# Expert up weights in one request of 4 MB, sent when the whole slot has been read

## The chip, the cores and the metric

The kernel runs on one core of a Trainium2 chip, as one program. The metric is the device time of one execution in microseconds (us); lower is better. All data are 32-bit floats. Five engines run their own instruction streams and meet at semaphores: TensorE (PE: matmuls, PEld: loading of the stationary operand), VectorE (DVE), ScalarE (ACT), GpSimd (POOL) and SyncE (SP). In this kernel SP computes nothing: it waits for semaphores and issues DMA requests, and 16 DMA engines carry them out.

## The reference, cut to what matters

The program is one inference step of a two-layer decoder for a prompt of 256 tokens and 8 sample tokens. Each layer has a mixer (RWKV-7 in layer 0, gated linear attention in layer 1) beside a cross-attention, and then a mixture of 32 experts. Each token is sent to two of the experts, but the kernel brings the weights of all 32 in from memory in each layer. One expert is:

```python
def run_block(args):
    xb, e = args
    gu = xb @ w_up[e]                                   # w_up[e]: 1024 x 1024, 4 MB
    return (jax.nn.silu(gu[:, :EXPERT_FF]) * gu[:, EXPERT_FF:]) @ w_down[e]   # w_down[e]: 512 x 1024, 2 MB
```

So each expert has 6 MB of weights, which are used once per layer. The change touches only how the 4 MB of `w_up[e]` are brought in.

## The kernel before

**Slots.** There are two slots for expert weights, 0 and 1, each with room for the up weights (eight blocks of 128 x 1024, `wup[j]`) and the down weights (four blocks of 128 x 1024, `wdn[j]`) of one expert. A third set of room (`THIRD`), borrowed from tiles of the mixer, is used once per layer, for expert 2. Expert 0 is read in slot 0 and expert 1 in slot 1 at the head of a layer; from expert 3 on the experts take slot 0 and slot 1 in turn (3 in slot 0, 4 in slot 1, and so on). In memory the up weights of an expert are laid out so that each of the 128 partitions takes 8 rows of 1024 numbers that follow each other, 32 KB, and the half of blocks 0 to 3, or 4 to 7, is 16 KB of these. The down weights are 16 KB for each partition.

**SP's order (line 526 and after).** SP's stream is written out by hand. Before the expert stage it issues the loads of experts 0, 1 and 2. Then `refill(e, j, after)` brings expert `e` into slot `j`, which expert `after` has read: it waits until TensorE has counted four up blocks of `after` on the semaphore `m_up` and issues the first half of the up weights (2 MB), waits for eight blocks and issues the second half, waits until the four down blocks of `after` are counted on `m_down`, and issues the down weights (2 MB). This is done for experts 3 to 31 in each layer, 29 times. All these requests are in one queue, SP's, and SP takes its waits one after the other. At the end of layer 0's experts SP issues loads for layer 1 (`load_w_in`, `load_cache`).

**TensorE's order (line 1436 and after).** `expert(e, ...)` computes the up part of expert `e` in eight steps `k`, one for each block (`up_k`, L1345). Before step 0 it waits for the landing of the first half (`wupa`) and before step 4 for that of the second (`wupb`). After step 1 it gathers the tokens of the next expert (`gather`, L1337), and after step 3 it computes the down part of the expert before (`down`, `down_f`, L1352), which itself waits for that expert's activations and for its down weights. Experts go in quads of four. In the first expert of a quad, after steps 3 to 7, five matmuls (`rows_sum`, L1400 and L1403) add the results of the quad before, and each of them waits for VectorE's addition of the one before it. When the last expert, 31, has its up part, only `down(31)` is left, then the last sums, and then layer 1 (or the last norm and the stores).

**Between the up and the down part** ScalarE takes the tanh (L1530), VectorE forms the product (L1912, L1914) and transposes it (L1916); then the down matmuls can start.

Of the kernel before, what the change touches and what calls it, by code (L numbers as in the profile page):

```python
# [14 lines left out]
KT = D // 128  # L15
# [24 lines left out]
NE = 32  # L40
# [6 lines left out]
UNITS_UP = D // 128  # L47
# [104 lines left out]
def build(nc, A, O, dbg=None):  # L152
    with ExitStack() as ctx:
        s = {n: ctx.enter_context(nc.semaphore(n)) for n in SEMS}
# [11 lines left out]
        wup = [t[:, 0:8192].rearrange("p (k n) -> p k n", k=KT) for t in slot[::-1]]  # L166
# [222 lines left out]
        def load_up_half(sp, e, sl, l, u, sem):  # L389
            ks = slice(u * KT // 2, (u + 1) * KT // 2)  # L390
            sp.dma_start(wup[sl][:, ks, :], A["exp_w_up"][l, bass.ds(e, 1)].rearrange("e (p k) n -> p (e k) n", p=128)[:, ks, :]).then_inc(sem, 16)

        def load_down(sp, e, sl, l, sem):
            w = A["exp_w_down"][l, bass.ds(e, 1)].rearrange("e (p k) n -> p (e k) n", p=128)
            if sl < THIRD:
                sp.dma_start(wdn[sl], w).then_inc(sem, 16)  # L396
            else:
                for u in range(2):
                    sp.dma_start(wdn_third[u], w[:, 2 * u:2 * u + 2, :]).then_inc(sem, 16)

        @block.sync
        def _(sp):
# [38 lines left out]
            for l in range(DEPTH):  # L441
# [83 lines left out]

                def refill(e, j, after):

                    for u in range(2):
                        sp.wait_ge(s["m_up"], UNITS_UP * (NE * l + after) + (u + 1) * KT // 2)
                        load_up_half(sp, e, j, l, u, s[f"wup{'ab'[u]}{j}"])  # L530
                    sp.wait_ge(s["m_down"], UNITS_DOWN * (NE * l + after + 1))
                    load_down(sp, e, j, l, s[f"wdn{j}"])

                refill(3, 0, 0)
                refill(4, 1, 1)
                with sp.Fori(2, NE // 2 - 1) as i:
                    refill(2 * i + 1, 0, 2 * i - 1)
                    refill(2 * i + 2, 1, 2 * i)
# [226 lines left out]
        def _(pe):  # L765
# [567 lines left out]
            def gather(s_done):  # L1333

                for t in range(3):
                    for strip in range(STRIPS):
                        last = pe.matmul(ps[0][strip * CAP:(strip + 1) * CAP, 0:DW], G[:, t, :],  # L1337
                                         h[:, t, strip * DW:(strip + 1) * DW],
                                         start=(t == 0), stop=(t == 2))
                last.then_inc(s_done, 1)  # L1340

            def up_k(slot_j, k, bank, par=0):

                for strip in range(STRIPS):
                    last = pe.matmul(ps[bank][strip * CAP:(strip + 1) * CAP, 0:2 * FW], xs[par][:, k, :],  # L1345
                                     up_cols(wup[slot_j], k, strip), start=(k == 0), stop=(k == KT - 1))
                return last
# [13 lines left out]
            for l in range(DEPTH):  # L1361
# [66 lines left out]
                def down(e, sl, par, loaded, started=True):  # L1428

                    pe.wait_ge(s["m_actT"], base + e + 1)  # L1430
                    if started:
                        pe.wait_ge(s["m_nat"], base + e - 1)
                    pe.wait_ge(s[f"wdn{sl}"], 2 * loaded if sl == THIRD else loaded)
                    for f in range(FF // 128):
                        down_f(sl, f, 6 + par).then_inc(s["m_down"], 1)

                def expert(e, sl, par, loaded, prev, between=lambda k: None, final=False):

                    pe.wait_ge(s["m_xs"], base + e + 1)
                    for k in range(KT):  # L1440
                        if k % (KT // 2) == 0:
                            pe.wait_ge(s[f"wup{'ab'[k // (KT // 2)]}{sl}"], loaded)
                        up_k(sl, k, 2 + par, par).then_inc(s["m_up"], 1)
                        if k == 1 and not final:
                            pe.wait_ge(s["m_G"], base + e + 2)
                            gather(s["m_xg_ps"])
                        if k == 3 and prev:
                            down(e - 1, *prev)
                        between(k)
# [3 lines left out]
                def quad(g, final=False):  # L1453

                    at = [loads[1] + 32 * g, loads[0] + 32 * g + 16, loads[1] + 32 * g + 16, loads[0] + 32 * g + 32]
                    prev = (0, 1, loads[0] + 32 * g)
                    for j in range(4):
                        sl = 1 - j % 2
                        between = (sum_between(g - 1), lambda k: None, places_between(g), lambda k: None)[j]
                        expert(4 * g + j, sl, j % 2, at[j], prev, between, final and j == 3)  # L1460
                        prev = (sl, j % 2, at[j])

                expert(0, 0, 0, loads[0] + 16, None)
                expert(1, 1, 1, loads[1] + 16, (0, 0, loads[0] + 16, l > 0))
                expert(2, THIRD, 0, 16 * (l + 1), (1, 1, loads[1] + 16, l > 0), places_between(0, l == 0))
                expert(3, 0, 1, loads[0] + 32, (THIRD, 0, 16 * (l + 1)))
# [933 lines left out]
```

## Time and profile before

| | |
|---|---|
| median of 3 runs | 1424.51 us (1424.47 to 1425.64) |
| the profiled execution, its own time | 1423.58 us |
| its span, first to last instruction | 1422.0 us |
| mean granted TensorE clock | 0.887 |
| busy: PE / PEld / DVE / ACT / POOL | 1089.8 / 641.4 / 471.0 / 255.1 / 127.2 us |
| DMA | 463.53 MB in 70509 packets, mean 326 GB/s |
| up weight requests into the slots | 124 of 2048 KB, median 21.5 us from issue to landing |
| down weight requests into the slots | 62 of 2048 KB, median 17.0 us from issue to landing |

In a row of the timeline stand the start in us from the span's beginning, the duration, engine, line and operation, the tile written and the tiles read, the count of instructions merged, and in brackets the idle time before and what ended it. SPq marks SP's queue of DMA issues; an issue that comes while SP waits is merged with the next, so that a long "x2" holds a wait. "From issue to landing" is the time until the semaphore of a request shows that all of it is there. The granted clock is a share of full speed: 1.00 is 2.4 GHz and 0.50 is 1.2 GHz.

### The profile page before, as it was taken

The numbers are of one execution on the slowest core, as the hardware profiler recorded it, in microseconds if no ns is written. First come the engines' busy times: TensorE is split into PE (matmuls) and PEld (weight loads), VectorE is DVE, ScalarE is ACT, GpSimd is POOL, SyncE is SP. The second block draws the span as 40 slices with busy tenths as digits, with TensorE's granted clock in tenths as the row PEclk, the third lists the DMA queues.
The fourth block names the chain that finished last, engine by engine and source line by source line (L and its number), as shares of the span: only waits on it lengthen the run. The fifth ranks groups of instructions, "written<-read, shape, count | busy, mean of one in ns | idle before, by whom it ended". The sixth has DMA issues, their size and how long they took to land.

```text
span 1422.0 us, 29723 instructions
## 1 busy us (share of the span) xinstructions
PE 1089.8 (77%) x12825; PEld 641.4 (45%) x12825; DVE 471.0 (33%) x1233; ACT 255.1 (18%) x668; POOL 127.2 (9%) x176
## 2 busy tenths in 40 slices
PE   7999999887666676666667899998766767667574
PEld 4577899654323233232334666655333333333232
DVE  3635565452212212212122453444212212122123
ACT  3223333211101101010112241111011010111102
POOL 3000399100000000000001010100000000000000
PEclk9999999999878878888787999999879888788788
DMA  9531500599999999999999155479999999999995
GB/s 337 164 104 65 129 4 4 166 430 423 427 428 428 428 428 428 429 428 430 428 427 326 48 156 170 137 323 423 427 427 429 428 429 428 429 429 428 429 427 211
DMA packets 70509, 463.53 MB, mean 326 GB/s; under 512 B 12082, under 2 KB 32828, under 8 KB 45404
## 3 DMA queue, kind: packets, MB, share of 16 engines
q1 hardware_dynamic: 68780, 456.01, 78.8%
q0 software_dynamic: 1648, 6.33, 1.6%
q8 instruction: 64, 1.05, 0.3%
q14 instruction: 17, 0.14, 0.0%
HBM read 455.73 MB, written 6.59 MB: 325 GB/s over the span
## 4 chain that ended last, share of the span: by engine, by line
PE 47%; DMA 44%; DVE 6%; issue 2%; SPq 1%; ACT 1%; POOL 0%; POOLq 0%; DVEq 0%; ACTq 0%
DMA slot<-in_exp_w_up 42%; PE bank L812 10%; PE bank L1345 7%; PE bank L1337 5%; PE bank L1133 4%; PE bank L1352 4%; PE bank L1202 3%; PE bank L1025 2%; PE bank L1016 1%; DMA slot<-in_exp_w_down 1%; PE bank L856 1%; PE bank L870 1%; SPq L396 1%; PE bank L782 1%; DVE arena L2084 1%
## 5 line engine op out<-in xcount | busy, mean ns | idle before, releaser
L1345 PE MATMUL bank<-slot,arena 128*32 128x256 f32 x3968 | 307.5, 436 | 221.1 <-DMA slot<-in_exp_w_up 219.7
L1345 PEld LDWEIGHTS bank<-slot,arena 128*32 128x32 f32 x3968 | 131.9, 123 | 372.9 <-issue 172.5
L1539 ACT COPY arena<-bank 32x256 f32<-32x256 f32 x252 | 91.6, 364 | 637.4 <-PE bank L1352 635.2
L1337 PE MATMUL bank<-h,arena 128*32 128x256 f32 x1536 | 141.2, 520 | 20.2 <-DVE arena L1903 20.2
L1907 DVE STREAM_TRANSPOSE arena<-bank 128x256 f32<-128x256 f32 x64 | 28.8, 450 | 343.5 <-PE bank L1337 343.5
L1352 PE MATMUL bank<-slot,arena 128*32 128x256 f32 x1984 | 120.3, 384 | 3.6 <-DMA slot<-in_exp_w_down 2.1
L1337 PEld LDWEIGHTS bank<-h,arena 128*32 128x32 f32 x1536 | 66.7, 150 | 88.1 <-issue 50.5
L1400 PE MATMUL bank<-arena 128*128 128x512 f32 x128 | 70.9, 640 | 34.3 <-ACT arena L1539 22.8
L618 POOL TENSOR_SCALAR arena<-arena 128x1 f32<-128x1 f32 (+2 forms) x18 | 4.6, 255 | 1020.6 <-ACT h L1516 982.5
L1352 PEld LDWEIGHTS bank<-slot,arena 128*32 128x32 f32 x1984 | 65.3, 112 | 50.4 <-issue 4.8
L2303 DVE TENSOR_TENSOR x<-bank,x 128x512 f32<-128x512 f32 x64 | 44.1, 691 | 126.4 <-PE bank L1400 126.1
L812 PE MATMUL bank<-slot 128*128 128x264 f32 x288 | 67.4, 390 | 0.7
L1912 DVE SCALAR_TENSOR_TENSOR arena<-arena,bank 128x128 f32<-128x128 f32 x64 | 18.5, 289 | 140.0 <-ACT arena L1530 139.6
L812 PEld LDWEIGHTS bank<-slot 128*128 128x128 f32 x288 | 53.8, 190 | 13.8 <-issue 2.0
L812 PE MATMUL bank<-hT,slot 128*96 128x264 f32 (+1 forms) x192 | 48.4, 415 | 1.4 <-ACT hT L1526 1.4
L1400 PEld LDWEIGHTS bank<-arena 128*128 128x128 f32 x128 | 19.4, 188 | 64.6 <-DVE x L2303 29.2
L1202 PE MATMUL bank<-slot,hT 128*128 128x384 f32 x128 | 43.1, 490 | 0.0
L1530 ACT ACTIVATE arena<-bank 128x128 f32<-128x128 f32 x64 | 17.8, 278 | 134.4 <-PE bank L1345 134.4
L812 PEld LDWEIGHTS bank<-hT,slot 128*96 128x96 f32 (+1 forms) x192 | 35.5, 187 | 13.2 <-ACT hT L1526 2.0
L1133 PE MATMUL bank<-slot 64*64 64x64 f32 x864 | 36.4, 226 | 3.1 <-DVE slot L2095 3.0
L1133 PEld LDWEIGHTS bank<-slot 64*64 64x64 f32 x864 | 32.6, 142 | 3.3 <-DVE slot L2095 3.3
L1202 PEld LDWEIGHTS bank<-slot,hT 128*128 128x128 f32 x128 | 23.8, 190 | 16.1 <-ACT slot L1547 0.8
(417 smaller groups left out, 1249.5 us busy)
## 6 DMA issues: line engine op xcount, KB each, us to landing
slot<-in_exp_w_up SPq DMA_DIRECT2D x124, 2048.0 KB, 21.5
slot<-in_exp_w_down SPq DMA_DIRECT2D x62, 2048.0 KB, 17.0
slot<-in_w_in SPq DMA_DIRECT2D x6, 1536.0 KB, 7.3
slot<-in_w_out SPq DMA_DIRECT2D x4, 2048.0 KB, 9.1
arena<-in_exp_w_up SPq DMA_DIRECT2D x4, 2048.0 KB, 26.4
slot<-in_w_in SPq DMA_DIRECT2D x3, 2048.0 KB, 9.9
slot<-in_w_in SPq DMA_DIRECT2D x5, 1024.0 KB, 8.1
slot<-in_cache_mem_k SPq DMA_DIRECT2D x4, 1024.0 KB, 14.1
```

The costliest lines, as they stand in the source:

```text
L812: last = pe.matmul(p[0:m, 0:n], w(k), rhs(k), start=(k == 0), stop=(k == kt - 1))
L1025: last = pe.matmul(p[:, :], mixedT[:, k, c:c + m], buf[n][:, k, :], start=(k == 0), stop=(k == KT - 1))
L1133: last[hf] = pe.matmul(ps[2 * PAIR[n] + hf][64 * u:64 * u + 64, C * q:C * (q + 1)], lt, rh, start=(i == 0), stop=(i == len(terms) - 1))
L1202: last = pe.matmul(p[:, 0:384], hT[:, k, 128 * t:128 * (t + 1)], buf[:, k, :], start=(k == 0), stop=(k == KT - 1))
L1337: last = pe.matmul(ps[0][strip * CAP:(strip + 1) * CAP, 0:DW], G[:, t, :], h[:, t, strip * DW:(strip + 1) * DW], start=(t == 0), stop=(t = ...
L1345: last = pe.matmul(ps[bank][strip * CAP:(strip + 1) * CAP, 0:2 * FW], xs[par][:, k, :], up_cols(wup[slot_j], k, strip), start=(k == 0), st ...
L1352: last = pe.matmul(ps[bank][strip * CAP:(strip + 1) * CAP, 0:DW], actT[:, f, :], down_unit(slot_j, f)[:, strip * DW:(strip + 1) * DW], sta ...
L1400: last = pe.matmul(ps[bank][:, :], S4T[:, c:c + 128], Y4[:, 512 * (n % 2):512 * (n % 2 + 1)], start=True, stop=True)
L1539: last = act.copy(Y4[CAP * j:CAP * (j + 1), DW * u:DW * (u + 1)], ps[6 + j % 2][CAP * u:CAP * (u + 1), 0:DW])
L1907: dve.transpose(xs[par], ps[0][:, 0:DW].rearrange("p (j k) -> p k j", k=KT)).then_inc(s_done, 1)
L1912: dve.scalar_tensor_tensor(out=ex, in0=ex, scalar=1.0, in1=gate, op0=ALU.add, op1=ALU.mult).then_inc(q[0], 1)
L2303: last = dve.tensor_tensor(x[:, t, cols], ps[bank][:, :], x[:, t, cols], ALU.add)
```

## The change

SP's `refill` issues the up weights of an expert as one request of 4 MB, after all eight up blocks of the expert that held the slot are counted, instead of two requests of 2 MB after four and after eight blocks. The one request counts on the semaphore of the first half (`wupa`). TensorE waits for it before step 0; its wait before step 4 now asks for the count that the loads at the head of the layer leave on `wupb`, one per layer and slot. The loads of experts 0, 1 and 2 and all down weights stay as they are.

```diff
                 def refill(e, j, after):
 
-                    for u in range(2):
-                        sp.wait_ge(s["m_up"], UNITS_UP * (NE * l + after) + (u + 1) * KT // 2)
-                        load_up_half(sp, e, j, l, u, s[f"wup{'ab'[u]}{j}"])
+                    sp.wait_ge(s["m_up"], UNITS_UP * (NE * l + after + 1))
+                    sp.dma_start(wup[j], A["exp_w_up"][l, bass.ds(e, 1)].rearrange("e (p k) n -> p (e k) n", p=128)).then_inc(s[f"wupa{j}"], 16)
                     sp.wait_ge(s["m_down"], UNITS_DOWN * (NE * l + after + 1))
                     load_down(sp, e, j, l, s[f"wdn{j}"])
...
                     for k in range(KT):
                         if k % (KT // 2) == 0:
-                            pe.wait_ge(s[f"wup{'ab'[k // (KT // 2)]}{sl}"], loaded)
+                            pe.wait_ge(s[f"wup{'ab'[k // (KT // 2)]}{sl}"], loaded if k == 0 else 16 * (l + 1))
                         up_k(sl, k, 2 + par, par).then_inc(s["m_up"], 1)
```

## Rows read from the trace of the kernel before

**Rows 1.** Page, part 2: rate of the DMA engines in 40 equal slices.

```profile
GB/s 337 164 104 65 129 4 4 166 430 423 427 428 428 428 428 428 429 428 430 428 427 326 48 156 170 137 323 423 427 427 429 428 429 428 429 429 428 429 427 211
```

**Rows 2.** Page, part 4: chain that ended last, share of the span by line.

```profile
DMA slot<-in_exp_w_up 42%; PE bank L812 10%; PE bank L1345 7%; PE bank L1337 5%; PE bank L1133 4%; PE bank L1352 4%; PE bank L1202 3%; PE bank L1025 2%; PE bank L1016 1%; DMA slot<-in_exp_w_down 1%; PE bank L856 1%; PE bank L870 1%; SPq L396 1%; PE bank L782 1%; DVE arena L2084 1%
```

**Rows 3.** Waits of PE, 340 to 757 us: total us, times, longest.

```profile
PE bank L1345 <- DMA slot<-in_exp_w_up: 110.9, 21, 7.6
```

**Rows 4.** Timeline of PE, layer 0: experts 8 to 12.

```profile
409.15 1.94 PE L1345 MATMUL bank<-slot,arena 128*32 128x256 f32 x16 [5.09 <-DMA slot<-in_exp_w_up]
...
424.91 0.64 PE L1345 MATMUL bank<-slot,arena 128*32 128x256 f32 x8
...
467.88 1.94 PE L1345 MATMUL bank<-slot,arena 128*32 128x256 f32 x16 [5.43 <-DMA slot<-in_exp_w_up]
```

**Rows 5.** Timeline of PE and SP: starts of three experts, issues for their slots.

```profile
417.35 8.72 SPq L391 DMA_DIRECT2D slot<-in_exp_w_up  x2
...
585.37 1.94 PE L1345 MATMUL bank<-slot,arena 128*32 128x256 f32 x16 [6.14 <-DMA slot<-in_exp_w_up]
...
600.91 0.33 SPq L391 DMA_DIRECT2D slot<-in_exp_w_up  x1
...
1056.88 1.94 PE L1345 MATMUL bank<-slot,arena 128*32 128x256 f32 x16 [6.42 <-DMA slot<-in_exp_w_up]
...
1073.87 0.33 SPq L391 DMA_DIRECT2D slot<-in_exp_w_up  x1
```

**Rows 6.** Timeline, end of the experts of layer 0.

```profile
747.23 3.64 PE L1345 MATMUL bank<-slot,arena 128*32 128x256 f32 x32 [4.50 <-DMA slot<-in_exp_w_up]
...
755.96 0.40 DVE L1916 STREAM_TRANSPOSE arena<-arena 128x128 f32<-128x128 f32 x1
...
757.07 1.94 PE L1352 MATMUL bank<-slot,arena 128*32 128x256 f32 x32 [2.13 <-DMA slot<-in_exp_w_down]
```

**Rows 7.** Timeline, end of the experts of layer 1.

```profile
1394.70 3.64 PE L1345 MATMUL bank<-slot,arena 128*32 128x256 f32 x32 [5.67 <-DMA slot<-in_exp_w_up]
...
1403.96 0.40 DVE L1916 STREAM_TRANSPOSE arena<-arena 128x128 f32<-128x128 f32 x1
...
1404.43 1.94 PE L1352 MATMUL bank<-slot,arena 128*32 128x256 f32 x32 [1.50 <-DVE arena L1916]
```

**Rows 8.** Windows: length, busy PE PEld DVE ACT POOL (count), PEclk, DMA share, GB/s.

```profile
747.50:751.50 4.00, 4.00 (x41) 2.04 (x37) 0.00 (x0) 0.00 (x0) 0.00 (x0) 0.50 1.03 438
```

**Rows 9.** Timeline of SP and PE: first weights of layer 1, their use.

```profile
753.27 2.06 SPq L412 DMA_DIRECT2D slot<-in_w_in  x2
...
773.28 10.35 PE L812 MATMUL bank<-hT,slot 128*128 128x264 f32 x32 [0.67 <-ACT hT L1526]
```

**Rows 10.** DMA issues at 753.27, 970.95, 279.41, 917.83: count, KB, us to landing.

```profile
slot<-in_w_in SPq DMA_DIRECT2D x1, 1024.0 KB, 8.1
...
slot<-in_exp_w_up SPq DMA_DIRECT2D x1, 2048.0 KB, 10.9
...
slot<-in_exp_w_down SPq DMA_DIRECT2D x1, 2048.0 KB, 9.0
...
slot<-in_exp_w_down SPq DMA_DIRECT2D x1, 2048.0 KB, 8.4
```

**Rows 11.** Timeline of SP, layer 1: first loads of the stage, first refill.

```profile
932.30 0.81 SPq L391 DMA_DIRECT2D slot<-in_exp_w_up  x2
...
970.95 2.06 SPq L391 DMA_DIRECT2D slot<-in_exp_w_up  x2
```

**Rows 12.** Windows after the issue at 932.30, columns as in rows 8.

```profile
932.50:933.00 0.50, 0.50 (x26) 0.50 (x22) 0.00 (x0) 0.50 (x1) 0.00 (x0) 1.00 0.00 0
933.00:933.50 0.50, 0.50 (x28) 0.50 (x20) 0.00 (x0) 0.33 (x2) 0.08 (x1) 1.00 1.75 360
```

**Rows 13.** DMA packets from 400 to 500 us, and from 26 to 28 us.

```profile
DMA packets 2948, 42.88 MB, mean 429 GB/s; under 512 B 331, under 2 KB 331, under 8 KB 331
...
DMA packets 693, 0.70 MB, mean 348 GB/s; under 512 B 16, under 2 KB 691, under 8 KB 693
```

## The prediction

> **What bounds the kernel now.** I read the page from the slices down. In the 40 slices the DMA rate stands at 427 to 430 GB/s in two long stretches, the two expert stages; elsewhere it falls away [rows 1]. The chain that ended last agrees: 42% of the span is the transfer of expert up weights into the slots, and the next entry, matmuls of the projections, has 10% [rows 2]. Between 340 and 757 us TensorE's up matmuls waited 110.9 us in 21 pieces for these transfers [rows 3]. So in an expert stage the queue sets the pace, and TensorE is there early and idles.
>
> The pace itself is read from four experts in a row (the loop body): expert 8 starts its up blocks at 409.15, expert 12 at 467.88, both released by a landing [rows 4]. That is 58.73 us for 12 requests of 2 MB, 4.89 us each, 14.68 us for an expert. TensorE needs less than that for three experts of four. The first of each four carries the sums of the four before: its last up block begins at 424.91 [rows 4], so it keeps its up slot for some 16.4 us after the first half landed. I read the same distance, from the start to the issue of the request that waits for block 8, for experts 4, 8, ..., 28 of both layers: 14 values, the shortest 600.91 - 585.37 = 15.54, the longest 1073.87 - 1056.88 = 16.99 [rows 5], middle 16.3 us. (A merged row of two issues ends with the second, which takes 0.33.)
>
> **The change part by part.** Each layer refills experts 3 to 31 in this way, 29 of them, 58 in all.
>
> *Issue and waits removed.* Per expert SP issues one request and waits once less, and TensorE's wait before block 4 asks for a count reached at the head of the layer. SP does nothing else in the loop, TensorE's wait was for a transfer which now lies before block 0. Worth 0. Behind SP's later up issue only the down request of the same expert is queued, and that waits for the down blocks of the slot, which follow the eighth up block in program order anyway. So nothing on SP gets late but the up request itself.
>
> *The landing TensorE waits for.* Block 0 now needs 4 MB. If the queue stays full, all 4 MB land when the second half landed, 4.89 us after the first. Inside the stage this costs nothing, since the queue sets the pace: TensorE idles 4.89 us earlier or later. It shows at the stage's end, where nothing is left to transfer. Layer 0: expert 31 starts at 747.23, its activations are ready at 755.96 + 0.40 = 756.36, and its down blocks start at 757.07, when the last down weights have landed [rows 6]. Afterwards it starts at 747.23 + 4.89 = 752.12, needs the same 756.36 - 747.23 = 9.13 us (blocks 0 to 3, down of expert 30, blocks 4 to 7, activations), is ready at 761.25 and starts down 0.03 later, 4.2 us later than now; the down weights have landed by then. Layer 1: start at 1394.70, ready at 1403.96 + 0.40 = 1404.36, down at 1404.43 [rows 7]. Afterwards 1394.70 + 4.89 + 9.66 = 1409.25, plus the 0.07 between, less 1404.43: 4.9 us. Together **+9.1 us**. Of the 9.13 us at least 4.0 run at a granted clock of 0.50, the lower level, after the engine had idled 4.5 us [rows 6, 8]; the work before moves too, so it will idle as long before the later start, and I keep the duration. How soon the clock rises varies: the 14 distances differ by 1.45 us. That puts 0.7 us either way on each layer's end. Could later work hide it? After layer 0 come sums and the norm, then a projection at 773.28 whose weights, issued after the down blocks of expert 30 at 753.27, landed 8.1 us on, at 761.4 [rows 9, 10]. They will be issued 4.9 us later, at 758.2, into a queue that has just emptied, and land near 767, against a need at 777.5. They neither hide the delay nor add to it.
>
> *The start of a stage.* The first refill waits for eight blocks of expert 0 instead of four. In layer 1 the halves are issued at 970.95 and, at the end of that merged row, at 970.95 + 2.06 - 0.33 = 972.68 [rows 11]. The first landed 10.9 us after issue, at 981.85 [rows 10]; its predecessor then landed about 4.89 before, near 977. One request at 972.68 is 4.3 us ahead of that, and layer 0 fills its queue in the same order. Worth 0 unless the queue counts as dry in the next step.
>
> *The queue runs shorter.* This is the price of waiting for block 8. Let all of expert 4g's up weights land at 0. Behind them are down 4g, up 4g+1 (two parts) and down 4g+1, the last landing at 4 x 4.89 = 19.56. The next request, up 4g+2, is issued when expert 4g's eighth block is read, at 15.5 to 17.0, middle 16.3. Now its first half goes out after block 4, for expert 8 at 417.35, 8.4 us before the second [rows 5]. What must a request's lead be? A request of 2 MB into an idle queue landed 8.4 and 9.0 us after issue [rows 10], 3.5 to 4.1 more than 4.89. If all of this stood between the issue and the flow, the landing would be late by 16.3 + 3.8 - 19.56 = 0.5 us, at most 16.3 + 4.1 - 19.56 = 0.8; over 7 such experts in 2 layers 7 to 12 us. At the other end it is 0: after the issue at 932.30 into an idle queue bytes move in the slice from 933.00 on [rows 11, 12], 0.7 us later, and 16.3 + 0.7 = 17.0 is before the predecessor's landing at 19.56. Any part of the 3.5 to 4.1 that follows the last byte is hidden by a full queue. I take 1 us in all, near the lower end, as the row on first bytes is the nearer one: here the queue is still moving when the request comes. The other three experts of four carry no sums and free their slots well before.
>
> *What a larger request saves in the queue.* Packets are as long as the contiguous run: from 400 to 500 us 2948 - 331 = 2617 packets carried 42.88 MB, 16 KB each, and the 331 under 512 B are 16 to a request. On 16 engines that is 611 ns for 16,384 B. From 26 to 28 us 693 packets of 1 KB took 16 x 2000 / 693 = 46.2 ns each [rows 13]. A line through both gives 27.2 GB/s per engine and 9.1 ns per packet. A 4 MB request has 32 KB runs; if they go as single packets, an engine has 8 packets fewer per expert: 73 ns, over 58 experts 4.2 us, and the small packet of the saved request adds about 0.5. Lower end: 0, if runs are cut at 16 KB or the 9.1 ns belong to short runs alone. Could larger packets cost? No row has one; an estimate of the same size, 4 us, bounds it. I take **-3 us**, since every row has the packet as long as the run.
>
> The Trainium skill has a rule against the change (DMA: Bandwidth & Descriptors, Rules for kernel authors): issue a transfer early and wait late, so that its fixed part overlaps. The lead of 3.3 us left at expert 4g agrees in direction, and its cost is the 1 us above. [...]
>
> **Sum.** 9.1 + 1 - 3 = +7.1 us. The profiled execution took 1423.58 (span 1422.0 and 1.58 around it); 1430.7 is expected for it. The median of the three runs, 1424.51, is 0.93 above, so the forecast is **1431.6 us**. Its own range: 9.1 with 1.4 either way, 0 to 2 for the queue, 0 to -4.7 for packets, so 1428 to 1437.
>
> **Rivals.**
> 1. *The queue runs dry at each fourth expert.* For it: 16.99 us of reading is the longest, and idle requests land late. Against it: bytes move 0.7 us after issue. At 0.5 to 0.8 us in 14 places and no gain from packets: 9.1 + 7 to 12, 1441 to 1446. With 7 and the gain, 1438.
> 2. *Larger packets speed the whole stage, so that it ends not slower.* Place: the queue in experts 3 to 31. A 2 MB request takes 4.89 us, and 4.82 by 27.2 GB/s on 16 engines; if both up parts lost this 0.073 us, 58 x 0.147 = 8.5 us would go, and the end be 1424.5 + 10.1 - 8.5 = 1426. It decides from 0.125 us per expert on (an expert's distance of 14.55 instead of 14.68): there 7.3 us are gained and the time is within 0.2% of now; from 0.22 us on it is faster. Against it: down requests keep their size, and only half the up packets go.
> 3. *Every request's fixed part is paid in a full queue too.* By the idle rows 3.5 us times 58, 203 us faster, 1222. Against it: the 4.89 us distance. [...]
> 4. *The change does not do what it says*: the 4 MB are cut into 16 KB packets. Then no gain, 1424.5 + 10.1 = 1434.6; it is inside the forecast's range.
>
> **How the numbers follow.** Forecast with rival 4: 0.64. Rival 1: 0.22. Rival 2: 0.12, of which 0.03 faster and the rest about no change. Rival 3: 0.01. A stage end hidden by something I overlooked: 0.01, no change. A difference of 0.2% (2.85 us) is about the least that a measurement of this kernel can tell from none. Slower 0.86, within 0.2% 0.10, faster 0.04. The range takes the forecast's own, half of rival 2's and the near part of rival 1: 1427 to 1440.
>
> **What would show it.** Right: expert 31's last down blocks start 4 to 5 us after the last landing of weights in both layers, each up request is 4 MB with 128 data packets, TensorE waits before block 0 only. The distance of experts 8 and 12 tells the rest: 58.5 for my sum, 59.2 or more if the queue runs dry, 58.2 or less for rival 2. Wrong: the DMA line falling inside the stage, a start of expert 4 later than its second half lands today, or an unchanged end.

## The result: 0.75% slower

The changed kernel took 1435.8 us in the median against 1424.71 for the kernel before, a ratio of 1.0075 with a 95% interval of 1.0056 to 1.0094: 10.7 us slower by this ratio, 8.0 to 13.4 (the two medians differ by 11.1). Measured again beside other kernels it was 1.0076 (1.0059 to 1.0093). The forecast was 1431.6 in a range of 1427 to 1440: the direction held and two of its three terms held roughly, the third was far too small.

The page of the profiled execution after the change, parts 2 and 4 (span 1431.1 us): the rate by slices, the packets of the span, and the chain by line.

```profile
GB/s 334 164 102 82 111 4 4 207 425 431 415 425 432 401 435 420 425 425 423 434 427 295 45 155 170 145 379 405 431 426 418 423 430 418 425 420 432 430 416 168
DMA packets 62156, 463.52 MB, mean 324 GB/s; under 512 B 11154, under 2 KB 31900, under 8 KB 44476
DMA slot<-in_exp_w_up 34%; PE bank L811 10%; PE bank L1344 9%; PE bank L1336 5%; PE bank L1399 5%; PE bank L1132 5%; PE bank L1351 4%; PE bank L1201 3%; DVE x L2302 2%; PE bank L1024 2%; PE bank L1015 1%; ACT arena L1538 1%; PE bank L855 1%; PE bank L869 1%; PE bank L781 1%
```

Against [rows 1] the rate in the expert stages is no longer level: slices of 415, 401 and 405 GB/s stand next to slices of 431 to 435. It goes higher than before and then falls. The prediction had named such a fall as a sign of being wrong. In the chain [rows 2] the up transfers lost 8% of the span, and TensorE's up matmuls (L1344, one line up from before) and the sums (L1399) gained: where the queue is short, they decide when it is filled again.

The timeline of TensorE and SP, experts 8, 10, 11 and 12 of layer 0, answers to [rows 4, 5]:

```profile
412.35 1.94 PE L1344 MATMUL bank<-slot,arena 128*32 128x256 f32 x16 [5.80 <-DMA slot<-in_exp_w_up]
...
428.31 0.33 SPq L529 DMA_DIRECT2D slot<-in_exp_w_up  x1
...
442.78 1.93 PE L1344 MATMUL bank<-slot,arena 128*32 128x256 f32 x16 [5.89 <-DMA slot<-in_exp_w_up]
457.30 1.93 PE L1344 MATMUL bank<-slot,arena 128*32 128x256 f32 x16 [5.38 <-DMA slot<-in_exp_w_up]
471.90 1.94 PE L1344 MATMUL bank<-slot,arena 128*32 128x256 f32 x16 [6.55 <-DMA slot<-in_exp_w_up]
```

Experts 10, 11 and 12 start 14.52 and 14.60 us apart, less than the 14.68 of before. Experts 8 and 10 are 30.43 apart, and twice such a distance would be 29.2 to 29.3: over 1 us is lost where SP could send expert 10's request only at 428.31, 16.0 after expert 8 had started. The rows of expert 9's down weights, the last request ahead of it (issued at 419.21), and of the request itself:

```profile
slot<-in_exp_w_down SPq DMA_DIRECT2D x1, 2048.0 KB, 12.6
...
slot<-in_exp_w_up SPq DMA_DIRECT2D x1, 4096.0 KB, 14.3
```

So the queue had not landed its last request when the new one came: it landed at 431.8, 3.5 us later. Windows around this place, and around the one that lost most, the request for expert 30 of layer 1, issued at 1376.01 (the last three numbers are PEclk, DMA share and GB/s; a window counts a packet whole where it starts, so short windows swing):

```profile
415.00:424.00 9.00, 7.17 (x88) 2.79 (x80) 1.49 (x3) 1.45 (x4) 0.00 (x0) 0.96 1.00 430
429.00:432.00 3.00, 1.63 (x36) 0.72 (x28) 2.72 (x8) 0.00 (x0) 0.00 (x0) 1.00 1.03 388
...
1376.00:1376.35 0.35, 0.35 (x8) 0.24 (x12) 0.00 (x0) 0.13 (x1) 0.00 (x0) 1.00 0.35 141
1376.35:1376.96 0.61, 0.61 (x20) 0.35 (x13) 0.27 (x1) 0.00 (x0) 0.00 (x0) 1.00 0.13 54
1376.96:1378.17 1.21, 0.52 (x12) 0.04 (x4) 1.17 (x4) 0.00 (x0) 0.00 (x0) 1.00 1.57 433
```

At the first place hardly any engine stands idle: the share stays at 1.03, but 388 GB/s move instead of 430, so packets take longer for their bytes. At the second the queue does run dry. An engine with work starts a packet of 16 KB every 0.61 us [rows 13], and from 1376.35 on a window of this length has a share of 0.13. Yet the predecessor, expert 29's down weights, issued at 1366.91, landed only at 1378.4, 2.4 us after the new issue:

```profile
slot<-in_exp_w_down SPq DMA_DIRECT2D x1, 2048.0 KB, 11.5
```

New bytes move from 1376.96 on, 0.95 us after the issue, and start slowly: 433 GB/s in 1.21 us are about 16 packets of 32 KB, one for each engine, and a share of 1.57 gives each some 1.9 us, where 1.21 is usual later. A queue that starts from nothing did the same before the change: by [rows 12] some 11 packets of 16 KB took 1.27 us each, against 0.61.

The ends of the two stages answer to [rows 6] and [rows 7]:

```profile
752.98 3.64 PE L1344 MATMUL bank<-slot,arena 128*32 128x256 f32 x32 [4.79 <-DMA slot<-in_exp_w_up]
...
761.38 0.40 DVE L1915 STREAM_TRANSPOSE arena<-arena 128x128 f32<-128x128 f32 x1
...
761.84 1.93 PE L1351 MATMUL bank<-slot,arena 128*32 128x256 f32 x32 [1.48 <-DVE arena L1915]
...
1406.42 3.20 PE L1344 MATMUL bank<-slot,arena 128*32 128x256 f32 x32 [5.54 <-DMA slot<-in_exp_w_up]
...
1414.09 0.40 DVE L1915 STREAM_TRANSPOSE arena<-arena 128x128 f32<-128x128 f32 x1
...
1414.55 1.93 PE L1351 MATMUL bank<-slot,arena 128*32 128x256 f32 x32 [1.48 <-DVE arena L1915]
```

Both last down parts now wait for VectorE, not for the weights: 8.86 and 8.13 us after the start of expert 31, whose weights landed as a whole.

### The profile page after: what moved, and what is told of

The parts are those of the page before. It is cut to its first block, busy times and chain, and to the rows that moved or that the text cites. A ratio compares the mean times of both kernels' runs of the same rounds, so it can differ in the third digit from the quotient of the medians.

```text
span 1431.1 us, 29509 instructions
## 1 busy us (share of the span) xinstructions
PE 1083.6 (76%) x12825; PEld 636.3 (44%) x12825; DVE 469.1 (33%) x1233; ACT 255.1 (18%) x668; POOL 128.2 (9%) x176
## 4 chain that ended last, share of the span: by engine, by line
PE 54%; DMA 34%; DVE 7%; ACT 2%; issue 2%; SPq 0%; POOL 0%; ACTq 0%; POOLq 0%; DVEq 0%
DMA slot<-in_exp_w_up 34%; PE bank L811 10%; PE bank L1344 9%; PE bank L1336 5%; PE bank L1399 5%; PE bank L1132 5%; PE bank L1351 4%; PE bank L1201 3%; DVE x L2302 2%; PE bank L1024 2%; PE bank L1015 1%; ACT arena L1538 1%; PE bank L855 1%; PE bank L869 1%; PE bank L781 1%
## 5 line engine op out<-in xcount | busy, mean ns | idle before, releaser
L1344 PE MATMUL bank<-slot,arena 128*32 128x256 f32 x3968 | 307.0, 436 | 238.7 <-DMA slot<-in_exp_w_up 238.0
L1344 PEld LDWEIGHTS bank<-slot,arena 128*32 128x32 f32 x3968 | 131.4, 123 | 389.8 <-issue 187.4
L1399 PE MATMUL bank<-arena 128*128 128x512 f32 x128 | 70.9, 640 | 33.3 <-ACT arena L1538 22.8
L1399 PEld LDWEIGHTS bank<-arena 128*128 128x128 f32 x128 | 19.4, 188 | 63.7 <-DVE x L2302 29.2
L811 PE MATMUL bank<-hT,slot 128*96 128x264 f32 (+1 forms) x192 | 45.5, 397 | 1.4 <-ACT hT L1525 1.4
```

The source lines that it names most:

```text
L811: last = pe.matmul(p[0:m, 0:n], w(k), rhs(k), start=(k == 0), stop=(k == kt - 1))
L1399: last = pe.matmul(ps[bank][:, :], S4T[:, c:c + 128], Y4[:, 512 * (n % 2):512 * (n % 2 + 1)], start=True, stop=True)
```

## The experiments

To compare kernels without the noise of the mixers I measure the *stages* in each profile: from the first gather (L1337 before) to the start of expert 31's down matmuls, both layers added. Before this is (757.07 - 311.55) + (1404.43 - 963.70) = 886.25 us; after, 901.87, and 902.80 in the second profile of the change. All ratios are against the kernel before, run beside it.

| kernel | stages, us | ratio (95% interval) |
|---|---|---|
| the change, first / again | 901.87 / 902.80 | 1.0075 (1.0056 to 1.0094) / 1.0076 (1.0059 to 1.0093) |
| late_issue | 886.31 | 1.0007 (0.9989 to 1.0024) |
| wait_both | 893.31 | 1.0050 (1.0031 to 1.0069) |
| late_both | 908.59 | 1.0147 (1.0125 to 1.0169) |
| last_halves | 891.64 | 1.0051 (1.0033 to 1.0069) |
| sums_halves | 892.99 | 1.0031 (1.0022 to 1.0040) |
| both_halves, first / again | 883.24 / 882.68 | 0.9995 (0.9986 to 1.0004) / 0.9985 (0.9970 to 1.0000) |
| quarters | 895.38 | 1.0072 (1.0059 to 1.0086) |
| sums_last | 889.68 | 1.0017 (1.0005 to 1.0030) |
| sums_last_31 | 883.69 | **0.9973 (0.9961 to 0.9985)** |
| sums_last_before | 886.40 | 1.0006 (0.9990 to 1.0023) |

**Sending late, alone.**

```diff
-                    for u in range(2):
-                        sp.wait_ge(s["m_up"], UNITS_UP * (NE * l + after) + (u + 1) * KT // 2)
+                    sp.wait_ge(s["m_up"], UNITS_UP * (NE * l + after + 1))
+                    for u in range(2):
                         load_up_half(sp, e, j, l, u, s[f"wup{'ab'[u]}{j}"])
```

> Two requests of 2 MB as before, but both sent only when all eight blocks of the slot are read; TensorE still starts on the first half. Theory A (the 11.1 us of the change are +9.1 at the two stage ends, -4.6 from half as many up packets, and some +6.5 because the queue runs dry at the first expert of each quad, and that only because TensorE starts 4.9 us later): the eighth block is read 16.3 us after the first half's landing, the predecessor lands at about 24.5, so 8 us of lead stay: no dry queue, no later end, within 2 us of before, 1423 to 1427. Theory B (the later sending alone starves the queue): +6 or more, 1431 and above.

No difference is seen: stages 886.31, ratio 1.0007. In layer 0 expert 8 started at 407.88 and both requests went out from 423.94 on, 16.1 later, as late as in the change; but here TensorE starts on the first half, and the predecessor lands at 407.88 + 24.5 = 432.3. A lead (from a request's issue to the landing of the one queued ahead of it) of 8 us is enough. Theory B falls.

**Waiting for both halves, alone.**

```diff
-                        if k % (KT // 2) == 0:
-                            pe.wait_ge(s[f"wup{'ab'[k // (KT // 2)]}{sl}"], loaded)
+                        if k == 0:
+                            for u in range(2):
+                                pe.wait_ge(s[f"wup{'ab'[u]}{sl}"], loaded)
```

> Only TensorE's wait is changed: it waits for both halves before block 0; requests are two of 2 MB, sent as before after four and eight blocks. Theory A: the stage ends alone, +9.1 us, 1433.8, with experts 8 and 12 still 58.73 us apart. Theory B (all of the loss comes from sending late): about no change, 1425. If the queue also runs dry here: over 1437.

Stages +7.1, 2.9 in layer 0 and 4.2 in layer 1, ratio 1.0050 (+7.1 us, 4.4 to 9.8). (Two expectations below reckon with 8.4 for the stage ends; the trace gives 7.1.) Experts 8 and 12 start 58.75 apart in the timeline of TensorE, so nothing is lost on the way, and the last down part of layer 0 waits for VectorE as in the change:

```profile
412.10 1.94 PE L1345 MATMUL bank<-slot,arena 128*32 128x256 f32 x16 [6.03 <-DMA slot<-in_exp_w_up]
...
470.85 1.94 PE L1345 MATMUL bank<-slot,arena 128*32 128x256 f32 x16 [6.35 <-DMA slot<-in_exp_w_up]
...
758.30 1.93 PE L1352 MATMUL bank<-slot,arena 128*32 128x256 f32 x32 [1.48 <-DVE arena L1917]
```

**Both together, in 2 MB requests** (the two edits above in one kernel).

> Both requests of 2 MB sent after eight blocks, and TensorE waits for both before block 0: the change without the larger request. Theory A: the gain of the larger packets is missing, 1435.8 + 4.6 = 1440.4, and a plain expert's distance is 14.68 us again instead of 14.60. Theory C (larger packets bring nothing; the change is the ends and noise): the same as the change, 1434 to 1437.

1.0147, +20.9 us, and 6.7 and 5.8 us more in the stages than the change. Theory C falls: without the larger packets it is worse. It came out slower still than theory A said, by 5 us. The places are the same; expert 20 of layer 0 is one, with the request sent 16.45 after the start and expert 22 starting 31.04 after it, 1.7 more than the 29.34 of an undisturbed pair:

```profile
591.30 1.94 PE L1345 MATMUL bank<-slot,arena 128*32 128x256 f32 x16 [5.24 <-DMA slot<-in_exp_w_up]
...
607.75 0.85 SPq L391 DMA_DIRECT2D slot<-in_exp_w_up  x2
...
622.34 1.93 PE L1345 MATMUL bank<-slot,arena 128*32 128x256 f32 x16 [5.92 <-DMA slot<-in_exp_w_up]
```

**Expert 31 in halves.**

```diff
-                refill(NE - 1, 0, NE - 3)
+                refill(NE - 1, 0, NE - 3, halves=True)
```

(`halves` takes the two waits and requests of before; TensorE's wait before block 4 counts this second load of slot 0.)

> The change, but expert 31 of each layer comes in two halves as before, sent after four and eight blocks, and TensorE starts it on the first half. Theory A: both stage ends are back, 1435.8 - 9.1 = 1426.7. Theory B (the queue is all of the loss): 1434 to 1436.

The stages are 10.2 us shorter than in the change. The late ends were 7.2 of that (see below), and the loss in the queue happened to be smaller in this profile, 11.1 us instead of 14.7 over the same 14 places. The time did not follow: 1.0051 against 1.0075, 3.4 us. Part of what the late ends cost may come back after the stage; see the points below.

**Halves where the sums hold the slot.** (Cut to SP's order; TensorE waits before block 4 only where the weights come in halves.)

```diff
-                with sp.Fori(2, NE // 2 - 1) as i:
-                    refill(2 * i + 1, 0, 2 * i - 1)
-                    refill(2 * i + 2, 1, 2 * i)
+                with sp.Fori(1, QUADS - 1) as g:
+                    refill(4 * g + 1, 0, 4 * g - 1)
+                    refill(4 * g + 2, 1, 4 * g, halves=True)
+                    refill(4 * g + 3, 0, 4 * g + 1)
+                    refill(4 * g + 4, 1, 4 * g + 2)
+                refill(NE - 3, 0, NE - 5)
+                refill(NE - 2, 1, NE - 4, halves=True)
```

> The change, but every expert whose slot is read by the first expert of a quad (6, 10, ..., 30) comes in two halves as before, sent after four and eight blocks; the others in 4 MB, expert 31 too. Theory A (queue runs dry only there, as the sums hold the slot for 16 us): no dry queue, the distance of experts 8 and 10 at 29.3 in all quads, ends still late, 21 of 29 up requests large: stages +8.4 - 3.4 = +5.0, time 1430. Theory D (any late large request starves the queue): as the change, 1435.

1.0031, +4.4 us, stages +6.7 where theory A had +5.0. (22 of the 29 requests are large, one more than the text on record says.) From expert 8 at 412.24 to expert 12 at 470.73 it took 58.49 us, close to four times 14.60: no loss is left there.

**These and expert 31 in halves.**

> As the one before, and expert 31 in halves too, so that TensorE starts it on the first half. Theory A: neither a dry queue nor late ends, only the gain of 20 of 29 large up requests per layer: -3.3 us, 1421 to 1422 against 1424.7, stages 883. If larger packets bring nothing: as before, 1425.

Stages 883.24 and 882.68, -3.0 and -3.6, as expected; the time gave -0.7 us (-2.0 to +0.6) in the first measurement. So it was run once more:

> The mixed version once more (4 MB except for experts 6, 10, ..., 30 and 31, which come in halves): in the trace its stages were 3.0 us shorter, in time 0.7 with an interval of 1.3 either way. If the 3.0 us are real and not given back: ratio 0.998. If the end of the program gives them back: 0.9995 again.

-2.1 us (-4.3 to 0.0). The gain in the stages is there twice. In time neither measurement sets it clear of zero, and by their middles two fifths to three quarters of it are lost again after the stages.

**Smaller packets.** (The counts that TensorE waits for on these semaphores rise with the number of requests.)

```diff
-            ks = slice(u * KT // 2, (u + 1) * KT // 2)
-            sp.dma_start(wup[sl][:, ks, :], ...).then_inc(sem, 16)
+            for v in range(2):
+                ks = slice((2 * u + v) * KT // 4, (2 * u + v + 1) * KT // 4)
+                sp.dma_start(wup[sl][:, ks, :], ...).then_inc(sem, 16)
```

> The kernel before with every half request cut into two of 1 MB (two blocks each), so that up packets are 8 KB instead of 16 KB; TensorE waits for both of a half. If a packet costs 9.1 ns beside its bytes: 16 packets more per engine and expert, 146 ns, and two small packets more, about 18 ns: an expert's distance 14.68 + 0.16 = 14.84, over 58 experts +9.5 us, 1434. If packet size does not matter here: as before, 1425.

1.0072, +10.3 us, stages +9.1. Experts 8 and 12 are 466.73 - 407.34 = 59.39 apart, 14.85 for an expert. The packets from 500 to 600 us, of this kernel and then of the change:

```profile
DMA packets 4852, 42.35 MB, mean 423 GB/s; under 512 B 537, under 2 KB 537, under 8 KB 537
```

```profile
DMA packets 1984, 42.99 MB, mean 430 GB/s; under 512 B 224, under 2 KB 224, under 8 KB 224
```

With [rows 13] this makes a series: an up packet of 8, 16 or 32 KB gives 14.85, 14.68 and 14.60 us for an expert, and 9.1 ns for each packet gives 14.84, 14.68 and 14.60. In the change 1984 - 224 = 1760 packets carry 42.99 MB, 24 KB in the mean, which is 32 KB for up and 16 for down in the ratio of their counts. The series alone can't tell a cost of each packet from one of each request, as four, two and one requests bring the up weights. The packets' own times can: in these 100 us the median is 0.313 us for 8 KB, 0.614 for 16 KB (kernel before) and 1.213 for 32 KB, so two small ones take 12 to 15 ns longer than one of twice their size, and the engines are busy throughout (101.0% of the time in quarters, 100.6% in the change), with no pause between requests.

**The change again**, beside these three.

> The change itself once more, beside the next three on one chip. From the first measurement: +11 us, ratio 1.0075. In the stages (first gather to the down blocks of expert 31) +8 to +16 us; the part in which the queue runs dry varies from run to run.

+10.8 us, stages +16.6.

**The slot freed sooner.** The sums go behind step 7 of a quad's first expert:

```diff
                     def step(k):
-                        n = k - 3
-                        if n == 0:
+                        for n in range(SUMS) if k == KT - 1 else ():
+                            if n == 0:
...
-                        if 0 <= n < SUMS:
-                            rows_sum(n, 4)
+                            rows_sum(n, 4)
```

> The change, and the five sums of a quad all placed after step 7 of the quad's first expert instead of one after each of steps 3 to 7: the slot's eighth block is read some 7 us sooner, while TensorE's work is the same and a few us longer without the overlap. If the dry queue comes from the late eighth block (theory A): lead some 10 us, no dry queue, experts 4g and 4g+2 29.2 to 29.3 apart everywhere, stages +8.4 - 4.7 = +4 over before (890), time 1425 to 1428. If it comes from any shorter queue (theory D): as the change, stages +12 to +16.

1.0017, +2.4 us, stages +3.4: the loss in the queue is gone with all requests large and late. TensorE and SP, experts 8, 10 and 12:

```profile
411.97 1.93 PE L1344 MATMUL bank<-slot,arena 128*32 128x256 f32 x16 [6.34 <-DMA slot<-in_exp_w_up]
...
421.88 0.33 SPq L529 DMA_DIRECT2D slot<-in_exp_w_up  x1
...
441.29 1.49 PE L1344 MATMUL bank<-slot,arena 128*32 128x256 f32 x16 [3.48 <-DMA slot<-in_exp_w_up]
...
470.41 1.94 PE L1344 MATMUL bank<-slot,arena 128*32 128x256 f32 x16 [6.44 <-DMA slot<-in_exp_w_up]
```

The request goes out 9.9 us after the start instead of 16.0, expert 10 starts 29.32 after expert 8, and the quad takes 58.44.

**That, with expert 31 in halves.**

> As the one before, with expert 31 in halves: no dry queue, no late ends, 56 large up requests. Theory A: stages 886.25 - 4.6 = 881.7, time 1419 to 1421 against 1423 to 1425. If the last sums of a stage get slower because TensorE's clock falls while it waits for the last down weights: up to 3 us of this is missing.

1420.53 us, ratio 0.9973 (0.9961 to 0.9985): 3.8 us faster than before, and the fastest version found. Stages 883.69 are 2 us more than theory A had. Its control, the kernel before with only the sums moved:

> Control: only the sums are moved, requests and waits as before. The queue sets the pace and is never short: stages 886 as before, no difference in time beyond 0.2%. If moving the sums is itself worth something, the two kernels above must be read against this one.

1.0006 (0.9990 to 1.0023), stages +0.15: no gain is seen from moving the sums by itself.

## Why the prediction was right, and where its size was off

**The stage ends (+9.1): right in mechanism, a little too large.** From the prediction's landing of the last up weights, 752.12 and 1399.59, the kernel before needed 4.95 and 4.84 us to the last down part. The change needs 8.86 and 8.13, so its ends cost 3.9 and 3.3, together 7.2; the second profile gives 8.9, and wait_both, which has the ends alone, 7.1 in its stages. In time wait_both shows the whole 7.1. Between pairs of kernels that differ in little else (the change and last_halves, sums_halves and both_halves, sums_last and sums_last_31) the stages differ by 10.2, 9.7 and 6.0 us and the times by 3.4, 5.1 and 6.3. The prediction's line that nothing later hides the delay missed a part of this that the traces show. Where the last down part waits longer for its weights, TensorE is slower afterwards. Windows from the last down part on, both_halves first, then the change again (PEclk is the third number from the end):

```profile
1400.00:1404.00 4.00, 2.56 (x32) 1.23 (x32) 0.85 (x2) 0.72 (x2) 0.00 (x0) 0.65 0.02 4
1404.00:1409.00 5.00, 4.75 (x13) 1.59 (x14) 1.50 (x3) 0.18 (x1) 0.00 (x0) 0.60 0.01 3
```

```profile
1420.50:1423.50 3.00, 1.93 (x32) 0.94 (x32) 0.88 (x3) 0.72 (x2) 0.00 (x0) 1.00 0.03 5
1423.50:1428.50 5.00, 4.42 (x16) 1.47 (x16) 3.26 (x7) 1.41 (x3) 0.74 (x2) 1.00 0.00 0
```

With a late end this wait was 1.48 us, for VectorE, and the clock stayed at 1.00 behind it. From the last down part to the end of the span it took 16.5 to 16.6 us in all six profiles with a late end (the change twice, wait_both, late_both, sums_halves, sums_last), and 17.4 to 19.6 in the eight others. Six of these (late_issue, last_halves, both profiles of both_halves, quarters, sums_last_31) had waited 2.1 to 3.0 us for weights; in each the mean clock was 0.60 to 0.66 in the 4 us from the last down part on, in the 5 us after these, or in both, and the part took 18.0 to 19.6. The length of the wait is not all of it: in layer 0 waits of 2.1 us (the kernel before) and 2.3 us (both_halves) left the clock at 1.00. In layer 1 the kernel before, with 17.6, had waited 1.5 us. The clock was at 1.00 there, and 2.06 us passed ahead of the last sums in which TensorE waited for nothing that the profile shows; why is open. Between the layers the same part is 205.6 us in the mean with late ends and 208.3 without, with a scatter of 2 to 3. Together that is an estimate of 5 us that come back, but of 2 against the profile of the kernel before alone (17.6 and 206.6); how much it is in time is not shown.

**Larger packets (-3): right in sign and near in size.** The series above makes it 0.08 us for an expert, 4.7 us over 58, the end of the stated bounds. The chance taken off for runs cut at 16 KB was not needed. The 9.1 ns itself hangs on rounding: with 1,024 B for each small packet the prediction's line gives 8.5.

**The shorter queue (+1): the step that was mis-sized, by more than ten times.** The distances of experts 4g and 4g + 2, less 29.30, add up to 14.7 us over the 14 places of the first profile of the change and to 15.0 in the second. The prediction's own sign says the same: experts 8 and 12 are 471.90 - 412.35 = 59.55 us apart, and 59.2 or more was to mean that the queue runs dry. Of the two rows at hand the prediction took the one on first bytes, which move 0.7 us after an issue into an idle queue (the edge of a window of 0.5 us; in the change it was 0.95), and concluded that a request 3.3 us ahead of the predecessor's landing is in time. It is not. A landing tells when the last of 16 DMA engines is done, and others run out before: at 1376.35 most had, 2 us ahead of the landing. The same could have been read before the change, from 752 to 755, with the last down weights landing at 757:

```profile
752.00:753.00 1.00, 1.00 (x24) 0.63 (x20) 0.00 (x0) 0.00 (x0) 0.00 (x0) 1.00 0.69 295
753.00:754.00 1.00, 1.00 (x24) 0.66 (x20) 0.00 (x0) 0.71 (x2) 0.00 (x0) 1.00 0.57 229
754.00:755.00 1.00, 0.94 (x20) 0.30 (x11) 0.00 (x0) 0.74 (x3) 0.00 (x0) 1.00 0.58 198
```

And the first packets of the new request are slow, as shown above. The other bound, the 3.5 to 4.1 us by which a request into an idle queue lands late [rows 10], was the nearer. It is still no law: the loss was 0.35 us in the mean of the 13 places where the request went out up to 16.1 us after the start, and 1.67 in the 15 where it went out later, between 0.0 and 3.5. The extremes in layer 1 of the first profile, for experts 20 and 28 (start, issue, and start of the expert two on):

```profile
1242.02 1.93 PE L1344 MATMUL bank<-slot,arena 128*32 128x256 f32 x16 [5.92 <-DMA slot<-in_exp_w_up]
...
1257.77 0.33 SPq L529 DMA_DIRECT2D slot<-in_exp_w_up  x1
...
1271.30 1.93 PE L1344 MATMUL bank<-slot,arena 128*32 128x256 f32 x16 [4.87 <-DMA slot<-in_exp_w_up]
...
1358.96 1.94 PE L1344 MATMUL bank<-slot,arena 128*32 128x256 f32 x16 [6.40 <-DMA slot<-in_exp_w_up]
...
1376.01 0.33 SPq L529 DMA_DIRECT2D slot<-in_exp_w_up  x1
...
1391.80 1.94 PE L1344 MATMUL bank<-slot,arena 128*32 128x256 f32 x16 [7.23 <-DMA slot<-in_exp_w_up]
```

15.75 and 29.28 for the one, 17.05 and 32.84 for the other. late_issue (a lead of 8 us) and sums_last (9.6) lose nothing, so the lead that is safe lies above 4 and at 8 or below. What decides inside the band, how unequal the engines stand or how the new request starts, is not settled. When the request goes out depends on TensorE's clock, as the kernel before shows. Expert 20 of layer 0, which kept its slot for 15.54 us, ran its first 2.5 us at the lower level, and expert 8 of layer 1, with 16.99, its first 5.0:

```profile
585.37:587.87 2.50, 2.50 (x24) 1.18 (x28) 0.00 (x0) 0.00 (x0) 0.00 (x0) 0.50 0.99 419
587.87:590.87 3.00, 3.00 (x60) 1.66 (x56) 0.45 (x1) 0.00 (x0) 0.00 (x0) 0.95 1.01 431
...
1056.88:1061.88 5.00, 5.00 (x48) 2.37 (x52) 0.44 (x1) 0.00 (x0) 0.00 (x0) 0.50 1.02 433
1061.88:1063.88 2.00, 2.00 (x36) 1.06 (x32) 0.01 (x1) 0.00 (x0) 0.00 (x0) 0.82 1.02 434
```

**The sum, closed for the stages.** First profile: 7.2 (ends) + 14.7 (queue) - 4.7 (packets) = 17.2, measured +15.6. Most of the rest is a place where the kernel before loses time too: experts 6 and 7 were 15.89 and 15.97 us apart in its two layers and are 14.53 and 14.51 now, 2.6 us less beyond the packets' share; what holds them up before is open. Against that, layer 1 lost 1.1 us at its start: expert 4 begins 39.1 us after the first gather, against 38.0 in wait_both (37.5 in the second profile). For the time the account stays open: 15.6 and 16.6 in the stages, less the 2 to 5 us that may come back, are 11 to 15, and 10.7 and 10.8 were measured.

That the time fell into the range is in part luck. The queue cost 14 us more than forecast and lay far outside its bounds of 0 to 2; smaller ends, larger packets' gain, experts 6 and 7 and time regained outside the stages, of which the last two were not foreseen, took most of that away again. Of the rivals, the first (queue dry at each fourth expert, 1438 with the gain of packets) was closer in mechanism than the forecast, and the measured median lies between the two. The second had its gain of packets, at 4.7 us half of what it needed. The third and fourth fell: no request's fixed part showed, and the packets are 32 KB.

The other steps: sending late cost nothing while the lead was 8 us (late_issue, stages +0.06); what fewer issues and waits are worth was not tried alone; the start of a stage lost nothing but for the 1.1 us above; and layer 1's first weights, issued at 758.70 (forecast 758.2), were not waited for.

## What to carry to other kernels

When a transfer queue sets the pace, a request's size matters little and its lead much: count, for the consumer that frees its buffer last, the time from the freeing to the landing of what is queued before, and keep well over 4 us of it (here leads of 2 to 4 us lost up to 3.5 us a place, and 8 or more none). A larger request moves both ends of that lead the wrong way, since the consumer starts later and the buffer comes free as a whole. Its small gain can be kept by reading the buffer out before doing other work (the sums), and by cutting the last request of a stage, where the consumer's start is on the path.

## What the runs showed of the hardware

- The cost of a packet beside its bytes, 9.1 ns on its engine from packets of 1 and 16 KB, held roughly at 8 and at 32 KB: 14.85, 14.68 and 14.60 us for an expert's 6 MB, and 12 to 15 ns by the packets' own times.
- The 16 DMA engines do not finish together: from 752 to 755, 5 to 2 us before the landing at 757, the share was 0.57 to 0.69. A request issued 2.4 us before its predecessor's landing still met idle engines (share 0.13 from 1376.35 to 1376.96).
- The first packets after such a gap are slow: some 1.9 us for 32 KB instead of 1.21, and 1.27 us for 16 KB instead of 0.61 where the queue started from nothing.
- A short wait can cost more than itself: the program's last part, from the last down matmuls on, took 16.5 to 17.6 us where TensorE had waited 1.5 us ahead of it and the clock stayed at 1.00, and 18.0 to 19.6 us at a mean clock of 0.60 to 0.66 in one or both of the first two stretches where it had waited 2.1 to 3.0 us for weights. Why is not shown: in layer 0 two waits of 2.1 and 2.3 us left the clock at 1.00.
